# Norm weights of tile 1 spread by products, late loads issued one by one, first row in halves, conv sums added first, four row slots moved

## The diff under test

1. At the start, tile 0's x is loaded in two halves, each with its own semaphore; the identity and the first norm's weights become one load (the weights move from `cols` to `konst`); GpSimd's loads of the remaining constants wait for the first weight unit instead of x.
2. In the experts of tile 1, `rows_back` goes. TensorE spreads ffn_norm_g over all partitions into psO by products with the identity (`gain_over`), and VectorE forms hrow from x_sb, the row's scale and psO, after 4 of the 10 slots of that stage (`mix(0.4)`) instead of before all of them.
3. In the first hybrid layer of tile 1, the six loads of ScalarE's queue (bias, log counts, four rows of norm weights) are no longer issued together: the first two follow u's eviction, the others are issued one at a time behind later evictions.
4. In both hybrid layers of tile 1, VectorE adds the four channel groups before the sum over partitions, so that one matmul with `ones` takes the place of four, twice per layer.
5. In both hybrid layers of tile 0, four slots move from the second group's stage to the third's.

```diff
-MIX2 = [[20, 37, 59], [43, 36, 49]]
+MIX2 = [[20, 33, 63], [43, 32, 53]]
...
                 dve.wait_ge(rsx_ready, t + 1)
                 if t == 0:
                     dve.wait_ge(grow_in, 16)
+                else:
+                    mix(0.4)
                 for d in range(4):
                     w = slice(512 * d, 512 * (d + 1))
                     if t == 1:
-                        dve.wait_ge(h2T_done, d + 1)
-                        V.tensor_scalar(hrow[:, 1, w], psX[:, d % 2, :], rsh[:, 1:2], None, ALU.mult).then_inc(h2T_taken, 1)
-                        continue
-                    own.add(V.scalar_tensor_tensor(out=hrow[:, t, w], in0=x_sb[:, t, w], scalar=rsh[:, t:t + 1], in1=grow[:, w],
-                                                   op0=ALU.mult, op1=ALU.mult))
+                        dve.wait_ge(gain_done, d + 1)
+                    own.add(V.scalar_tensor_tensor(out=hrow[:, t, w], in0=x_sb[:, t, w], scalar=rsh[:, t:t + 1],
+                                                   in1=psO[:, d, :] if t else grow[:, w], op0=ALU.mult, op1=ALU.mult))
                 own.own()
                 if t == 1:
-                    dve.wait_ge(h2T_taken, 4)
+                    dve.sem_inc(gain_taken, 1)
                 mix(1.0)
...
                     if g == 2:
                         mix(0.24 * last)
+                        if t == 1:
+                            dve.wait_ge(conv_done, l + 1)
+                            link(V.tensor_reduce(crs, cacc.rearrange("p c s -> p s c"), AX, ALU.add))
+                            dve.sem_inc(csum_ready, 1)
                         dve.wait_ge(cm_done, r)
                         link(V.tensor_scalar(cmean, psX[:, 1, 0:P], 1.0 / 512, None, ALU.mult))
                         link(V.tensor_tensor(cacc, cacc, over(cmean, CC), ALU.subtract))
                         dve.sem_inc(cc_ready, 1)
                         if t == 1:
+                            dve.wait_ge(csq_ready, r)
+                            link(V.tensor_reduce(cmean, csq.rearrange("p c s -> p s c"), AX, ALU.add))
+                            dve.sem_inc(csum_ready, 1)
                             turn_k(kind, i, l, g)
...
-            pool.wait_ge(x_in, 16)
-            pool.dma_start(kst[:, P:NKONST], a["konst"][:, P:NKONST]).then_inc(k_in, 16)
-            pool.dma_start(cols[:, DC:NCOLS], a["cols"][:, DC:NCOLS]).then_inc(k_in, 16)
+            pool.wait_ge(arrived[0], 16)
+            pool.dma_start(kst[:, P + DC:NKONST], a["konst"][:, P + DC:NKONST]).then_inc(k_in, 16)
+            pool.dma_start(cols[:, :], a["cols"]).then_inc(k_in, 16)
...
-            sp.dma_start(x_sb[:, 0, :], a["x"][:, 0, :]).then_inc(x_in, 16)
+            sp.dma_start(x_sb[:, 0, 0:D // 2], a["x"][:, 0, 0:D // 2]).then_inc(x_left_in, 16)
+            sp.dma_start(x_sb[:, 0, D // 2:D], a["x"][:, 0, D // 2:D]).then_inc(x_in, 16)
...
-                act.dma_start(kst[:, 0:P], a["konst"][:, 0:P]).then_inc(first_in, 16)
-                act.dma_start(cols[:, 0:DC], a["cols"][:, 0:DC]).then_inc(first_in, 16)
+                act.dma_start(kst[:, 0:P + DC], a["konst"][:, 0:P + DC]).then_inc(first_in, 16)
...
                 if l == 0 and t == 1:
                     layer_squares(0, 2)
+                A(u_n, taken(("b", l, t, "u", 0)), ACT.Copy).then_inc(chunk_taken, 1)
+                if r == 3:
                     act.dma_start(bias2[:, :, 0:P], a["bias_t"][:, :, 0:P]).then_inc(bias_in, 16)
                     act.dma_start(lnc_far, a["log_count"][:, :, 0:P]).then_inc(bias_in, 16)
-                    for dst, name, at_ in ((ln_g, "ln_g", D), (ln_b, "ln_b", D), (ln_g0, "ln_g", 0), (ln_b0, "ln_b", 0)):
-                        act.dma_start(dst, bass.AP(tensor=a[name].tensor, offset=at_, ap=[[0, P], [1, D]])).then_inc(lnrow_in, 16)
-                A(u_n, taken(("b", l, t, "u", 0)), ACT.Copy).then_inc(chunk_taken, 1)
...
+                    if r == 3 and g < 2:
+                        ln_row((ln_g, ln_g0)[g], "ln_g", (D, 0)[g])
                     A(k_raw, taken(("b", l, t, "k", g)), ACT.Copy).then_inc(chunk_taken, 1)
...
                     A(value_parts(kind, i, l, t)[-1], taken(("b", l, t, "v", g)), ACT.Copy).then_inc(chunk_taken, 1)
+                    if r == 3 and g < 2:
+                        ln_row((ln_b, ln_b0)[g], "ln_b", (D, 0)[g])
...
+            def ln_row(dst, name, at_):
+
+                act.dma_start(dst, bass.AP(tensor=a[name].tensor, offset=at_, ap=[[0, P], [1, D]])).then_inc(lnrow_in, 16)
...
+                    elif q == 2 and between is not None:
+                        between()
                     units(c, q, q + 1, 4, hT)
...
                 def x_here(r):
                     if r == 0:
-                        pe.wait_ge(x_in, 16)
-                        pe.wait_ge(first_in, 32)
+                        pe.wait_ge(first_in, 16)
+                    pe.wait_ge(x_left_in if r < 2 else x_in, 16)
...
                     if i == 0:
                         pe.wait_ge(sk_in, 16 * (t + 1))
                         pe.wait_ge(x_added, 4 * (t + 1))
+                        if t == 1:
+                            pe.wait_ge(gain_taken, 1)
...
-                x_first(split, x_sb[:, t, :], lambda r: pe.wait_ge(x_added, 4 * t + r + 1), ("e", t, "pq", 0))
+                x_first(split, x_sb[:, t, :], lambda r: pe.wait_ge(x_added, 4 * t + r + 1), ("e", t, "pq", 0),
+                        gain_over if t == 1 else None)
...
-                    if t == 1 and i == 1:
-                        rows_back(0, 2)
-                        units(c, 1, 2, 4, hT)
-                        rows_back(2, 4)
-                        pe.wait_ge(h2T_taken, 4)
-                        keys_T(0)
-                        units(c, 2, 3, 4, hT)
-                        scores(0)
-                        units(c, 3, 4, 4, hT)
...
+            def gain_over():
+
+                for d in range(4):
                     for j in range(4):
-                        last = TR(psX[:, r % 2, P * j:P * (j + 1)], hT[:, 4 * r + j, :], ident)
-                    last.then_inc(h2T_done, 1)
+                        last = MM(psO[:, d, P * j:P * (j + 1)], col("ffn_g", 4 * d + j).to_broadcast([P, P]), ident, start=True, stop=True)
+                    last.then_inc(gain_done, 1)
...
+                        if t:
+                            pe.wait_ge(csum_ready, 2 * l + 1)
+                            MM(psX[:, 1, 0:P], ones, crs, start=True, stop=True).then_inc(cm_done, 1)
...
+                        if t:
+                            pe.wait_ge(csum_ready, 2 * l + 2)
+                            MM(psX[:, 1, P:2 * P], ones, cmean, start=True, stop=True).then_inc(cv_done, 1)
```

More of the change, by code:

```diff
@@ L38 @@
 N1 = 8
-COLS = [("mix_g", 16), ("qlat_g", 4), ("kvlat_g", 4), ("mq_g", 1), ("mk_g", 1), ("fq_g", 1), ("fk_g", 1),
+COLS = [("qlat_g", 4), ("kvlat_g", 4), ("mq_g", 1), ("mk_g", 1), ("fq_g", 1), ("fk_g", 1),
         ("conv_w", 2 * CC * TAPS), ("conv_b", 2 * CC), ("cln_g", 2 * CC), ("cln_b", 2 * CC), ("head_g", 2),
@@ L48 @@
     NCOLS += _n
-KONST = [("ident", P), ("ones", P), ("tri", P), ("aid", P), ("mask", S), ("iota", TOPK), ("eps6", 1), ("eps5", 1),
+KONST = [("ident", P), ("mix_g", DC), ("ones", P), ("tri", P), ("aid", P), ("mask", S), ("iota", TOPK), ("eps6", 1), ("eps5", 1),
          ("lsc128", 1), ("lsc192", 1), ("one", 1)]
@@ L201, in col @@
         def col(name, i=0):
+            if name == "mix_g":
+                return kst[:, KOL[name] + i:KOL[name] + i + 1]
             return cols[:, COL[name] + i:COL[name] + i + 1]
@@ L284, in build @@
         bgrow = rows[:, 0:2, :].rearrange("p a d -> p (a d)")
-        names = ["unit_used", "proj_ready", "bank_done", "x_in", "x1_in", "in_in", "first_in", "booted", "h2T_done", "h2T_taken", "chunk_taken", "act_own", "dve_own", "pool_own",
+        names = ["unit_used", "proj_ready", "bank_done", "x_in", "x_left_in", "x1_in", "in_in", "first_in", "booted", "gain_done", "gain_taken", "chunk_taken", "act_own", "dve_own", "pool_own",
                  "k_in", "h_norm", "xt_done", "xt_act", "xt_dve", "rope_arg", "rope_sin", "lam_dot", "lam_exp", "lat_scaled", "latT_done",
@@ L292, in build @@
                  "ssum_ready", "rsx_ready", "grow_in", "sk_in", "pqT_done", "pqT_ready", "sc_done", "sc_taken", "top_sub",
-                 "top_exp", "ids_ready", "row_used", "gelu_done", "x_final", "bias_in", "h_gated", "hT_done", "h_in", "conv_done", "conv_dve",
+                 "top_exp", "ids_ready", "row_used", "gelu_done", "x_final", "bias_in", "h_gated", "hT_done", "h_in", "conv_done", "csum_ready", "conv_dve",
                  "cm_done", "cc_ready", "csq_ready", "cv_done", "crs_ready", "cn_ready", "conv_act", "xh_ready",
@@ L296, in build @@
         sems = {n: sem(n) for n in names}
-        (unit_used, proj_ready, bank_done, x_in, x1_in, in_in, first_in, booted, h2T_done, h2T_taken, chunk_taken, act_own, dve_own, pool_own,
```

(50 more changed lines are left out.)

## What the kernel has to compute

```python
# first block
h = rms_norm(x, mix_norm_g)                       # 2048 columns
proj = h @ w_in                                   # then 8 head groups of attention (fox, mla)
x = x + (attention * sigmoid(gates)) @ w_out
h2 = rms_norm(x, ffn_norm_g)
q = h2 @ w_peer_q                                 # product keys: top 16 experts of each of 8 heads
a = einsum('td,thkd->thk', h2, u[experts])        # 128 gathered rows of u per token
x = x + einsum('thk,thkd->td', gates * gelu(a), v[experts])   # 128 gathered rows of v per token
# two hybrid layers, each:
proj = x @ w_in                                   # diff attention, dilated attention, u, glu
h = depthwise_conv31(u * sigmoid(glu)) + conv_b   # causal, 512 channels
h = silu(layer_norm(h, cln_g, cln_b)) @ w_pw      # mean and variance over the 512 channels
x = layer_norm(ALPHA * x + concat(ya, yb, yc) @ w_out, ln_g, ln_b)
```

## Baseline

| | |
|---|---|
| median of 3 runs | 3230.13 us (3229.79 to 3232.44) |
| the profiled execution | 3231.43 us, its span 3229.6 us |
| TensorE busy | 2475.9 us, 77% of the span |
| VectorE busy | 1874.4 us, 58% |
| GpSimd busy | 928.7 us, 29% |
| ScalarE busy | 459.2 us, 14% |
| DMA, mean over the span | 370 GB/s, 1193.46 MB |
| DMA from 640 to 1500 us, and from 1580 to 1620 us | 420 and 422 GB/s, busy share 1.01 |
| TensorE busy from 30 to 100 us | 68.08 of 70 us |
| TensorE busy from 2680 to 2900 us | 218.91 of 220 us, DMA 297 GB/s |

### One profiled run, no edit

One profiled execution on the slowest core, in us unless ns is written; L12 is line 12 of the kernel. 1 busy time (PEld: TensorE's weight loads), 2 busy tenths in 40 slices (PEclk: granted clock), 3 DMA queues, 4 the chain that ended last, 5 costly groups with the idle time before them and its releaser, 6 DMA issues.

```text
span 3229.6 us, 19340 instructions
## 1 busy us (share of the span) xinstructions
PE 2475.9 (77%) x6564; PEld 1172.0 (36%) x6564; DVE 1874.4 (58%) x2830; ACT 459.2 (14%) x1126; POOL 928.7 (29%) x649
## 2 busy tenths in 40 slices
PE   8999999837757767576788276555645689999998
PEld 4444444413323333233333123222322234444443
DVE  1332333967576576665698857674985653452533
ACT  3222122111101110111101001010100111111111
POOL 0000000345343344333333334431432323500710
PEclk9999999967878888887999698788878889999999
DMA  9888887999999999999999999999999998887886
GB/s 333 279 293 274 286 284 275 418 421 418 421 416 420 422 417 421 422 421 417 356 416 421 404 422 421 422 413 421 421 400 422 421 376 331 290 293 274 279 285 232
DMA packets 169553, 1193.46 MB, mean 370 GB/s; under 512 B 18600, under 2 KB 22328, under 8 KB 25328
## 3 DMA queue, kind: packets, MB, share of 16 engines
q1 hardware_dynamic: 90320, 644.13, 52.6%
q0 software_dynamic: 74192, 538.86, 40.3%
q10 hardware_dynamic: 4944, 9.25, 0.8%
HBM read 1190.07 MB, written 2.10 MB: 369 GB/s over the span
## 4 chain that ended last, share of the span: by engine, by line
DMA 20%; PE 17%; DVE 10%; issue 2%; POOL 2%; ACT 0%; DVEq 0%; ACTq 0%
PE psP L1339 13%; DMA rows<-in_peer_v,tk 11%; DMA rows<-in_peer_u,tk 8%; DVE x_sb L371 3%; PE psO L1373 3%; DVE rows L363 2%; POOL rows L944 2%; DVE work L387 1%; PE psO L1381 1%; DMA hrow<-in_peer_u,tk 1%; DVE hrow L363 0%; DMA ring<-in_w 0%; PE psX L1470 0%; POOL hrow L944 0%; DVE kv L676 0%
## 5 line engine op out<-in xcount | busy, mean ns | idle before, releaser
L1339 PE MATMUL psP<-ring,hT 128*128 128x512 f32 x3584 | 1636.2, 611 | 109.4 <-DMA ring<-in_w 104.8
L1339 PEld LDWEIGHTS psP<-ring,hT 128*128 128x128 f32 x3584 | 685.9, 196 | 990.2 <-issue 812.5
L371 DVE SCALAR_TENSOR_TENSOR x_sb<-rows,tk,x_sb 128x2048 f32<-128x2048 f32 x223 | 524.4, 2351 | 237.8 <-DMA rows<-in_peer_v,tk 218.2
L944 POOL DMA_INDIRECT rows<-in_peer_u,tk x222 | 349.4, 1574 | 1074.6 <-DVEq L732 553.4
L363 DVE CUSTOM_DVE_ANT_0 rows<-rows,hrow 128x2048 f32<-128x2048 f32 x222 | 504.0, 2291 | 207.0 <-DMA rows<-in_peer_u,tk 202.4
L944 POOL DMA_INDIRECT rows<-in_peer_v,tk x223 | 332.5, 1491 | 576.6 <-DVE x_sb L371 511.1
L1373 PE MATMUL psO<-ring,work 128*128 128x512 f32 x832 | 384.2, 615 | 0.5 <-DMA ring<-in_w 0.5
L409 DVE STREAM_TRANSPOSE work<-work 32x128 f32<-32x128 f32 (+1 forms) x640 | 206.4, 323 | 147.4 <-ACT work L1235 87.7
L1373 PEld LDWEIGHTS psO<-ring,work 128*128 128x128 f32 x832 | 161.4, 199 | 187.4 <-issue 186.0
L1480 PE MATMUL psX<-kst,work 128*128 128x128 f32 x68 | 17.9, 415 | 253.0 <-DVEq L526 201.7
L1065 ACT ACTIVATE work<-work,small 128x256 f32<-128x256 f32 (+1 forms) x128 | 56.6, 444 | 481.0 <-DVEq L505 481.0
(11 more groups left out here) (352 smaller groups left out, 1622.6 us busy)
## 6 DMA issues: line engine op xcount, KB each, us to landing
ring<-in_w SPq DMA_DIRECT2D x572, 1024.0 KB, 9.0
ring<-in_wq SPq DMA_DIRECT2D x32, 1024.0 KB, 5.0
ring<-in_w SPq DMA_DIRECT2D x8, 512.0 KB, 5.4
rows<-in_peer_v,tk POOLq DMA_INDIRECT x223, 21.6
rows<-in_peer_u,tk POOLq DMA_INDIRECT x222, 20.1
x_sb<-in_x SPq DMA_DIRECT2D x2, 1024.0 KB, 5.9
rows<-in_gate_bias SPq DMA_DIRECT2D x1, 2048.0 KB, 12.2
work<-in_sub_keys ACTq DMA_DIRECT2D x2, 1024.0 KB, 7.9
```

The lines of the kernel that those rows point to most:

```text
L371: V.scalar_tensor_tensor(out=x_sb[:, t, :], in0=row_buf(n), scalar=dots[t][:, k:k + 1], in1=x_sb[:, t, :], op0=ALU.mult, op1=ALU.add).then ...
L944: pool.indirect_dma_start(out=row_buf(n), out_offset=None, in_=a["peer_u" if s < SLOTS else "peer_v"], in_offset=bass.IndirectOffsetOnAxis ...
L1339: last = MM(psP[:, c % 2, 0:wide], src[:, kk, :], w[:, k, :], start=(kk == 0 and not begun), stop=(kk == 4 * nu - 1))
```

## Timing with the edit

The kernel needs nearly the same time, 0.45% less.

The kernel with the change takes 3215.99 us (median of 6 runs, 3213.3 to 3219.43), the kernel before 3230.37 us beside it. The ratio is 0.9955, with a 95% interval from 0.9945 to 0.9965: 14.4 us less. The profiled execution took 3215.02 us, its span is 3212.9 us.

The account below looks back on a forecast made before the run. TensorE bounds the first and last parts, the DMA engines at about 420 GB/s the middle; 3 + 6 + 3 + 3 = 15 us, less 1 us for losses, gave 3216 us, between 3207 and 3225.

Parts of the forecast that it names:

- 1 us for losses: Whole kernel: an allowance of 1 us taken off the 15 us sum of the gains.
- the hole in the gathers: Tile 1's experts: with four slots ahead the first buffer comes free about 15 us earlier, worth 6 us.
- the late loads: First hybrid layer of tile 1: spreading six loads cuts TensorE's waits for weights (1.34 and 1.55 us), about 3 us.
- the conv sums: Hybrid layers of tile 1: one matmul instead of four (1.05 us) saves 0.8 us four times, 3 us.
- the start: Start of the kernel: one load instead of two and half of x ahead let TensorE begin about 3 us earlier.
- the rate: Tile 1's experts: DMA at 420 GB/s instead of 292 for 15 us, 4.6 us, plus about 1.5 us in the next stretch.
- nothing gives it back: First part: the start's lead of about 3 us is kept, as TensorE stays busy.
- The moved slots: Tile 0's hybrid layers: four slots moved per layer count for nothing, since the bytes stay the same.
- The prediction's risk: End of tile 0's layers: VectorE's slots fall behind TensorE, adding 20 us and giving 3235 us; chance of slower 0.05.

## Review

### Why the prediction was right in total and missed in some steps

The prediction was 3216 us by a sum of 15 us, less 1 us for losses; measured were 3215.99 us, a ratio of 0.9955 [0.9945, 0.9965] to the kernel before. The gain comes from four places. The largest is the hole in the gathers of tile 1's experts, where the DMA engines are the limit: they lost 13.4 us there before the change and 7.1 us after, and with that stage alone put back 5.4 us of the gain go. In the other three TensorE is the limit: by the profiled executions the late loads give 3.8 us, the conv sums 2.7 us and the start 2.2 us. These four make 14.1 us. That the total was met so closely is partly luck: the late loads gave more than forecast, the other three less, and the 1 us allowed for losses took up the rest.

- **The hole in the gathers (forecast 6 us): right in size, wrong in where it comes back.** The forecast was the DMA time that lies idle while VectorE, waiting for TensorE, frees no row buffer. With the stage of tile 1's experts alone put back, the kernel took 3219.24 us, ratio 0.9972 [0.996, 0.9984], and the stretch from there to the last two passes grew by 5.4 us. The mechanism held: VectorE sat idle for 18.04 us, and with slots ahead of that wait GpSimd's pause fell from 46.61 to 31.04 us. The step that failed is the rate: the prediction let the DMA engines run at 420 GB/s as soon as the first buffer came free, 4.6 us of gain in 15 us and 1.5 us later. Measured were 320 GB/s instead of 292 in those 15 us, worth 28 × 15 / 421 = 1.0 us, and 422 instead of 332 in the next 20 us, worth 90 × 20 / 421 = 4.3 us. It is not the gathers that were slow: with the old turning back of rows and the four slots ahead the gathers started at the same moment and the first 15 us moved 391 GB/s. The products hold TensorE for 3.6 us just ahead of that stretch, and in these it uses no weight unit: SyncE issued none between 1539.0 and 1546.0 us, where with the old turning back of rows one went out at 1542.3 us.
- **What the hole was owed to.** The prediction named the four slots ahead. With the old turning back of rows and the four slots ahead of it the kernel took 3215.62 us (ratio 0.995 [0.9936, 0.9963]): the products are not needed. With the products and no slots ahead it took 3216.67 us (0.9961 [0.9948, 0.9975]), and GpSimd's pause was 34.70 us, nearer to the 31.04 us of the whole change than to the 46.61 us before. The times of these two do not differ from the whole change beyond their intervals. What counts is that row buffers come free earlier, either by slots ahead of the wait for TensorE's rows or by a form of hrow that does not wait for them.
- **A lead is not a gain.** Of the 512 gathers, the 273rd was issued 17.6 us earlier (1659.1 against 1676.7 us), the 401st only 7.7 us (2158.4 against 2166.1) and the last 7.2 us (2603.6 against 2610.9). Rows fetched early take DMA time from weights that then come later: weight units issued between 1546 and 1557 us took 7.9 to 12.4 us to land, those issued between 1544 and 1557 us before the change 4.8 to 5.0 us. What remains is the DMA time no longer lost. Adding up (421 − rate) × length / 421 over windows of 10 us, the DMA engines lost 13.4 us between 1520 and 1580 us before and 7.1 us after: the bytes forecast the gain, the lead does not. The three other forms of this stage bear that out. The DMA engines lost 12.7 us with the stage as before, 8.5 us with the products and no slots ahead, and 5.0 us with the old turning back and slots ahead; from the stage to the last two passes these kernels took 1108.33, 1105.37 and 1100.15 us, the whole change with its 7.1 us 1102.93 us.
- **The late loads (forecast 3 us): too low.** Six loads issued together by ScalarE made TensorE wait for weights. The prediction added two waits, 1.34 and 1.55 us, and left a third of 0.93 us out; the three make 3.82 us. All three went, and with the six loads put together again the waits came back as 3.6 us and the last stretch grew by 3.8 us (3217.7 us in all, ratio 0.9964 [0.995, 0.9977]). Between 2640 and 2680 us weight units landed 9.4 us after issue with the loads in flight together and 4.9 us with them spread (medians). On this the Trainium skill, DMA: Bandwidth & Descriptors, section "Issuing engines are not separate DMA queues", says that transfers started by different engines share the same 16 DMA engines and interleave; the trace agrees, as loads of ScalarE's queue doubled the time to landing of SyncE's.
- **The conv sums (forecast 3 us): right, by the timelines alone.** One short matmul takes the place of four after VectorE has added the groups. From the first conv sum to the end of that chunk TensorE took 15.52 us before (2839.24 to 2854.76) and 14.18 us after (2825.33 to 2839.51), 1.34 us per layer and 2.7 us for two. The prediction took the 1.05 us of the four's records; the next matmul starts 0.9 us behind them, and 0.22 us behind the one. VectorE's additions took 1.04 us each, and TensorE waited for neither. No kernel was run with this part alone put back.
- **The start (forecast 3 us): the size was near, "nothing gives it back" failed.** The first transposes came 3.6 us earlier, at 5.25 us, but the first gather 2.4 us earlier. The prediction held that nothing later gives the lead back, as TensorE stays busy; but TensorE's pace doubled only 1.7 us earlier (13.03 against 14.70 us, see the last section), and the first eight records of the projection took 5.64 us instead of 4.86 us. With the start put back alone the kernel took 3216.96 us, ratio 0.9966 [0.9954, 0.9978], which does not tell the 2.2 us of the first stretch from zero.
- **The moved slots (forecast nothing): right, and for a reason that was not given.** The prediction counted nothing since the bytes stay the same. With the four slots of each layer put back the kernel took 3213.87 us, ratio 0.9947 [0.9934, 0.9961]. Moved, they fill 2.5 us of DMA idle time in tile 0's second layer and add 2.5 us to TensorE's wait for the last slots (4.77 against 2.25 us). The prediction's risk, that VectorE's slots end some 20 us behind TensorE, did not come.
- **What stays open.** The profiled spans differ by 16.7 us and not by 14.1. From tile 1's experts to the last two passes the kernel is 7.5 us shorter, of which that stage gives 5.4 us and the slots 0.45 us, which is inside the scatter of 1 us; some 1.6 us there have no cause shown, and neither has 0.5 us or so of the last two passes (7.0 less 3.8 less 2.7). Both are of the size of the scatter, and the medians differ by 14.4 us only. By the times alone neither the late loads nor the start, put back one at a time, differ from the whole change beyond the intervals; for these two the traces carry the argument.

### What to carry to other kernels

Where transfers bound a stretch, price a change by the bandwidth that lies idle in its holes, window by window; how much earlier a transfer is issued says little, since the lead melts as the bytes behind it wait: here 17.6 us of lead came with some 5 us of gain. Look for work that frees buffers and needs nothing of the engine being waited for, and put it ahead of the wait. Loads that nobody needs yet should not be issued together where a stream of weights feeds a busy engine.

### What the runs showed that was not expected

A product with the identity costs twice a transpose: the 16 products that spread the weights hold TensorE for 3.57 us (1538.78 to 1542.35 us), 0.22 us each, while 8 transposes of the same 128 × 128 float32 size hold it for 0.87 us (1548.99 to 1549.86 us), 0.11 us each. A product shows as two records and a transpose as one.

The first projection matmuls of the launch run at half the pace. After the change the weight loads of TensorE stand some 0.86 us apart until 13.03 us and 0.43 us after that; before it, until 14.70 us. That is the pace of the 1.2 GHz level: ahead of tile 1's experts, where the granted clock is 0.50, they stand 0.85 us apart too. Lines of TensorE's weight loads after the change:

```profile
11.56 0.34 PEld L1355 LDWEIGHTS psP<-ring,hT 128*128 128x128 f32 x1 [0.52 <-issue]
12.41 0.34 PEld L1355 LDWEIGHTS psP<-ring,hT 128*128 128x128 f32 x1 [0.52 <-issue]
13.03 0.19 PEld L1355 LDWEIGHTS psP<-ring,hT 128*128 128x128 f32 x1 [0.28 <-issue]
13.46 0.19 PEld L1355 LDWEIGHTS psP<-ring,hT 128*128 128x128 f32 x1 [0.24 <-issue]
...
1516.16 0.34 PEld L1399 LDWEIGHTS psO<-ring,work 128*128 128x128 f32 x1 [0.52 <-issue]
1517.01 0.34 PEld L1399 LDWEIGHTS psO<-ring,work 128*128 128x128 f32 x1 [0.52 <-issue]
```

The views by windows give a clock of 1.00, the 2.4 GHz level, from the first microsecond on. But the trace's records of the granted clock begin only at 12.79 us after the change and at 14.68 us before it, just where the pace doubles, so the 1.00 ahead of them is not a measured clock. So a start 3.3 us earlier of the first projection (8.84 against 12.15 us) moved the change of pace by only 1.7 us. No run tried to move it further.
